# Up-projection and absorption of the latent queries in whole fp32, a moved rotary product, and new homes for head 0's values and head 1's keys

**Profile.** One profiled execution on the slowest core, in us unless ns is written; L12 is line 12 of the kernel. 1 busy time (PEld: TensorE's weight loads), 2 busy tenths in 40 slices (PEclk: granted clock), 3 DMA queues, 4 the chain that ended last, 5 costly groups with the idle time before them and its releaser, 6 DMA issues. The chain is left out here.

```text
span 704.7 us, 10979 instructions; the slowest of 8 cores (697.9 to 704.7 us)
## 1 busy us (share of the span) xinstructions
PE 666.7 (95%) x4254; PEld 579.8 (82%) x4254; DVE 501.0 (71%) x847; ACT 325.5 (46%) x511; POOL 100.3 (14%) x75
## 2 busy tenths in 40 slices
PE   4998999999999997799999989999999999999995
PEld 4886889989899896588888866766889998889994
DVE  5578989999997998376676658858766655555554
ACT  5665143743743475534334333422465444455443
POOL 2224212323323135230000011000000000000001
PEclk9998999999999999789999999999999999999998
DMA  7873423315323406445544140002836666666621
GB/s 181 257 225 95 120 65 90 96 60 155 94 61 95 151 17 168 105 111 118 128 101 92 31 149 1 1 0 64 292 111 229 203 187 199 185 190 191 184 89 60
DMA packets 71092, 87.26 MB, mean 124 GB/s; under 512 B 37368, under 2 KB 55608, under 8 KB 70392
## 3 DMA queue, kind: packets, MB, share of 16 engines
q1 hardware_dynamic: 71041, 86.57, 42.8%
HBM read 72.79 MB, written 13.80 MB: 123 GB/s over the span
## 5 line engine op out<-in xcount | busy, mean ns | idle before, releaser
L248 PE MATMUL psum<-k_work_hi,p_wk_hi 128*128 128x256 f32 (+1 forms) x384 | 110.6, 288 | 1.6 <-DVE p_wk_lo L531 1.4
L248 PE MATMUL psum<-k_work_hi,p_wk_lo 128*128 128x256 f32 (+1 forms) x384 | 107.8, 281 | 0.0
L248 PE MATMUL psum<-k_work_lo,p_wk_hi 128*128 128x256 f32 (+1 forms) x384 | 107.7, 280 | 0.0
L1834 DVE TENSOR_TENSOR c_w_lo<-k_w_raw,c_w_hi 128x1024 fp32r<-128x1024 f32 x48 | 58.5, 1222 | 31.1 <-ACT c_w_hi L1754 31.0
L248 PEld LDWEIGHTS psum<-k_work_hi,p_wk_hi 128*128 128x128 f32 (+1 forms) x384 | 69.3, 181 | 4.3 <-DVE p_wk_lo L531 3.8
L248 PEld LDWEIGHTS psum<-k_work_lo,p_wk_hi 128*128 128x128 f32 (+1 forms) x384 | 69.3, 181 | 0.5
L248 PEld LDWEIGHTS psum<-k_work_hi,p_wk_lo 128*128 128x128 f32 (+1 forms) x384 | 69.4, 181 | 0.0
L248 PE MATMUL psum<-k_value_hi,k_work_hi 128*128 128x512 f32 x128 | 52.7, 412 | 0.5 <-DVE p_sums_home L549 0.5
L248 PE MATMUL psum<-k_value_hi,k_work_lo 128*128 128x512 f32 x128 | 52.0, 406 | 0.0
L1754 ACT ACTIVATE c_w_hi<-k_w_raw 128x1024 fp32r<-128x1024 f32 x48 | 49.0, 1046 | 3.5 <-PEq L1480 3.1
L1948 PE MATMUL psum<-k_work_hi,c_w_hi 128*128 128x256 f32 x176 | 49.3, 280 | 0.5 <-DVE k_work_lo L1839 0.5
(11 more groups left out here) (284 smaller groups left out, 1899.9 us busy)
## 6 DMA issues: line engine op xcount, KB each, us to landing
k_w_raw<-w_ff SPq DMA_DIRECT2D x64, 512.0 KB, 4.4
k_work_raw<-x_t SPq DMA_DIRECT2D x32, 256.0 KB, 4.4
feat<-k_latt SPq DMA_DIRECT2D x32, 256.0 KB, 2.9
v_dram<-p_raw_rest SPq DMA_DIRECT2D x16, 256.0 KB, 3.4
k_w_raw<-w_o SPq DMA_DIRECT2D x8, 512.0 KB, 7.8
p_raw_rest<-w_kv SPq DMA_DIRECT2D x5, 612.0 KB, 5.7
p_wk_hi<-feat SPq DMA_DIRECT2D x4, 512.0 KB
p_wk_lo<-feat SPq DMA_DIRECT2D x4, 512.0 KB, 6.3
```

The costliest lines, as they stand in the source:

```text
L248: op = nc.tensor.matmul(out, w[i], a[j], start=start and k == 0, stop=stop and k == 2, skip_group_check=shared)
L1834: nc.vector.tensor_tensor(w_lo[i % RING], raw[:, i % RAW, :], w_hi[i % RING].bitcast(F32), ALU.subtract).then_inc(w_ready, 1)
```

**Old kernel.**

| what | value |
|---|---|
| median of 3 runs | 707.87 us (707.22 to 710.03) |
| the profiled execution's own time | 706.51 us |
| span of its slowest core, core 3 | 704.7 us |
| spans of the 8 cores | 697.9 to 704.7 us |
| PE busy | 666.7 us (95%), 4254 matmul records |
| DVE busy | 501.0 us (71%) |
| ACT busy | 325.5 us (46%) |
| POOL busy | 100.3 us (14%) |
| q1 DMA queue | 86.57 MB, 42.8% of 16 engines |

**Computes.**

```python
h = _rmsnorm(x, g_mix)                         # (2048, 1024)
p = h @ w_in      # fq, fk, fv (8 heads x 64), forget gates, q_lat 256, kv_lat 128, k_rope 32
# group A: softmax(fq fk^T / 8 + gate bias, causal) fv
# group B (latent attention):
cq = heads(_rmsnorm(q_lat, g_q) @ w_q_up)      # per head 64 plain and 32 rotary columns
q_mla = concat([cq[..., :64], _rope(cq[..., 64:], pos)])
ckv = heads(_rmsnorm(kv_lat, g_kv) @ w_kv_up)  # per head 64 key and 64 value columns
# softmax over chunks of 64 tokens, scale 1/sqrt(96), then w_o, residual, MLP, final norm
```

**Modification.**

1. **Whole fp32 for the latent queries.** `norm_query` writes one fp32 result, `ql_n`. `query_up` multiplies it with the raw `w_q_up` (16 matmuls in place of 48), and `absorb_heads` the fp32 `nq` with the raw `w_absorb` (8 in place of 24). The halves of all four operands go: ACT loses the copies of the raw `w_q_up` and `w_absorb` and keeps two scalings for `nq`, DVE loses a cast and three subtractions (two of them `nq`'s low halves, L734), POOL two subtractions (L380 and that of `w_absorb`).
2. **Order on PE.** The sum over the last latent block's squares moves ahead of the keys' second half. The rotary products move ahead of the last block's first half of values.
3. **Order on DVE, ACT and POOL.** The last latent block's variance and reciprocal move ahead of the second half of keys; ACT's root moves between the two key halves. POOL adds the rotary parts before it makes the low half of head 0 to 3's queries, and sets the ones beside the values at other places.
4. **Homes.** Even heads' values and odd heads' swap homes: head 0's go to the latent columns of `p_wk_hi`, free when the last latent columns are made; 14 of 16 tiles load early (12 before). Head 1's keys go to the second half of `k_work_hi` and `k_work_lo`, which holds block 7's activations. SP's program changes with that.

```diff
-    up_hi_flat, up_lo_flat = keep["work_hi"][:, W_UP:2 * W_UP], keep["work_lo"][:, W_UP:2 * W_UP]
-
-    up = [keep[k][:, W_UP:2 * W_UP].rearrange("p (i c) -> p i c", i=2) for k in ("work_hi", "work_lo")]
+    up = keep["work_raw"][:, :].rearrange("p (i c) -> p i c", i=2)
...
-        pool.wait_ge(up_high, 1)
-        nc.gpsimd.tensor_tensor(up_lo_flat, keep["work_raw"][:, :], up_hi_flat.bitcast(F32), ALU.subtract
-                                ).then_inc(up_ready, 1)
...
-        act.wait_ge(up_landed, 16)
-        act.wait_ge(v_done, 2 * (LAST - 1))
-        nc.scalar.activation(up_hi_flat, keep["work_raw"][:, :], ACT.Copy).then_inc(up_high, 1)
         latent_square(LAST)
         gates(LAST)
-        for b in range(2):
-            high_keys(LAST, b)
+        high_keys(LAST, 0)
         deviation(("lat", LAST))
+        high_keys(LAST, 1)
...
         read_keys(LAST, 0)
+        variance(("lat", LAST))
         gate_sums(LAST)
+        inverse(("lat", LAST), lat_n[:, :])
         read_keys(LAST, 1)
-        variance(("lat", LAST))
-        inverse(("lat", LAST), lat_n[:, :])
         norm_latent(LAST)
...
-        for b in range(2):
-            dve.wait_ge(plain_high, b + 1)
-            nc.vector.scalar_tensor_tensor(nq[1][:, cols(b, 2)], by_halves(k_ps[b]), MLA_K ** -0.5,
-                                           nq[0][:, cols(b, 2)].bitcast(F32), ALU.mult, ALU.subtract
-                                           ).then_inc(nq_ready, 1)
...
             for i in range(2):
-                op = product(out, [w[:, i, cols(m, P)] for w in up],
-                             [q[:, i, :] for q in (keep["ql_hi"], keep["ql_lo"])], i == 0, i == 1)
+                op = nc.tensor.matmul(out, up[:, i, cols(m, P)], ql_n[:, i, :], start=i == 0, stop=i == 1)
...
+                if n == LAST and b == 0:
+                    latent_sums(n)
...
             if n == LAST:
-                latent_sums(n)
+                pe.wait_ge(up_landed, 16)
+                pe.wait_ge(q_split, 1)
+                for t in range(2):
+                    for m in (2 * t, 2 * t + 1):
+                        last = query_up(rope_ps[t][:, m % 2, :], 4 + m)
+                    last.then_inc(rope_done, 1)
...
-    v_even = p.value_rest[:, 0:KT * V_COLS].bitcast(F32).rearrange("p (t d) -> p t d", d=V_COLS)
-    v_odd = wk_hi[:, :, COL_LAT:COL_LAT + 2 * V_COLS].bitcast(F32).rearrange("p c (t d) -> p c t d", t=2)
+    v_first = wk_hi[:, :, COL_LAT:COL_LAT + 2 * V_COLS].bitcast(F32).rearrange("p c (t d) -> p c t d", t=2)
+    v_second = p.value_rest[:, 0:KT * V_COLS].bitcast(F32).rearrange("p (t d) -> p t d", d=V_COLS)
...
+        sp.wait_ge(p.lm_done, LAST)
+        for t in range(2):
+            sp.wait_ge(p.v_stored[t], 16 * (LAST - 1))
+        EARLY = KT // 2 - 1
+        load_first_values(0, slice(0, EARLY), v_front_landed)
+
+        sp.wait_ge(p.v_done, 2 * (LAST - 1))
+        load_keys(1)
+        load_one(1)
...
-                last = product(out, [w[rows, h // 2, :] for w in absorb], [q[rows, h // 2, :] for q in nq], True, True)
+                last = nc.tensor.matmul(out, keep["absorb_raw"][rows, h // 2, :], p.nq[rows, h // 2, :], start=True, stop=True)
...
-        pe.wait_ge(p.nq_ready, 2)
-        pe.wait_ge(p.absorb_split, 1)
+        pe.wait_ge(p.plain_high, 2)
+        pe.wait_ge(p.absorb_landed, 16)
```

More of the change, by code:

```diff
@@ L106 @@
     nq: Any
-    absorb: Any
     value_part: Any
@@ L205, in project @@
     plain_done, plain_high = sem("plain_done"), sem("plain_high")
-    absorb_high, absorb_split = sem("absorb_high"), sem("absorb_split")
-    nq_ready = sem("nq_ready")
-    nq = [w[:, :, COL_LAT:COL_LAT + P].rearrange("p (m b) c -> p m b c", b=2) for w in (wk_hi, wk_lo)]
-    absorb = [keep[k][:, :, :].rearrange("p a b -> p (a b)").rearrange("p (m c) -> p m c", c=P) for k in ("ql_hi", "ql_lo")]
-    def by_halves(ps):
-        return ps[:, :, :].rearrange("p m (b c) -> p m b c", b=2)
+    nq, ql_n = sums_home[:, 0:4, :], sb("ql_n", [P, 2, OWN])
     q_chunk_done, k_done, lm_done, v_done = sem("q_chunk_done"), sem("k_done"), sem("lm_done"), sem("v_done")
@@ L843, in _ @@
                 latent_sums(n)
-        pe.wait_ge(up_ready, 1)
-        pe.wait_ge(var_done, ORDER["x", LAST] + 1)
-        for t in range(2):
-            for m in (2 * t, 2 * t + 1):
-                last = query_up(rope_ps[t][:, m % 2, :], 4 + m)
-            last.then_inc(rope_done, 1)
         pe.wait_ge(k_read, 2 * LAST)
@@ L1018, in load_one, with load_first_values, load_second_values @@
                          ).then_inc(one_landed[s], 16)
[L1020 to L1023 removed]
+        def load_first_values(h, pairs, landed):
             for t in range(2):
[L1025 removed]
+                sp.dma_start(v_first[:, pairs, t, 0:HD], v_dram[h, :, 2 * pairs.start + t:2 * pairs.stop:2, :]).then_inc(landed, 16)
+        def load_second_values(h):
+            sp.dma_start(v_second[:, :, 0:HD], v_dram[h]).then_inc(v_landed[1], 16)
         sp.wait_ge(p.q_sums_done, 1)
         sp.dma_start(max_masks[0], io["max_masks"][:, 0, :]).then_inc(masks_landed[0], 16)
[L1029 to L1030 removed]
         sp.wait_ge(p.k_done, 2 * LAST)
@@ L1099, in rotary_rest @@
             pool.wait_ge(qr_ready, half + 1)
-        low_queries(0)
-        for r in range(2):
-            add_rotary(r)
-        pool.wait_ge(p.rope_added, 2)
-        pool.wait_ge(p.absorb_high, 1)
-        nc.gpsimd.tensor_tensor(absorb[1], keep["absorb_raw"][:, :, :], absorb[0].bitcast(F32), ALU.subtract
-                                ).then_inc(p.absorb_split, 1)
-        pool.wait_ge(p.absorb_split, 1)
-        for r in range(2, 4):
+        pool.wait_ge(p.lm_done, LAST)
+        nc.gpsimd.memset(v_first[:, :, :, HD:], 1.0).then_inc(ones_set, 1)
+        pool.wait_ge(ones_set, 1)
+        pool.wait_ge(p.k_low, 2 * LAST)
+        for r in range(4):
             add_rotary(r)
         pool.wait_ge(p.rope_added, 4)
+        low_queries(0)
         pool.wait_ge(p.v_done, 2 * LAST)
-        nc.gpsimd.memset(v_even[:, :, HD:], 1.0).then_inc(ones_set, 1)
-        pool.wait_ge(ones_set, 1)
         rotary_rest(0)
-        pool.wait_ge(abs_done, 2)
-        nc.gpsimd.memset(v_odd[:, :, :, HD:], 1.0).then_inc(ones_set, 1)
+        nc.gpsimd.memset(v_second[:, :, HD:], 1.0).then_inc(ones_set, 1)
         heads = cols(1, GROUP)
@@ L1181, in _ @@
             act.wait_ge(p.plain_done, b + 1)
-            nc.scalar.activation(nq[0][:, cols(b, 2)], p.by_halves(p.plain_ps[b]), ACT.Copy, scale=MLA_K ** -0.5
+            nc.scalar.activation(p.nq[:, cols(b, 2), :], p.plain_ps[b][:, :, :], ACT.Copy, scale=MLA_K ** -0.5
                                  ).then_inc(p.plain_high, 1)
-        act.wait_ge(p.absorb_landed, 16)
-        nc.scalar.activation(absorb[0], keep["absorb_raw"][:, :, :], ACT.Copy).then_inc(p.absorb_high, 1)
         repeat_keys(0)
@@ L1281, in _ @@
     def _(pe):
-        def product(out, w, a, start, stop):
-            for k, (i, j) in enumerate(((0, 0), (0, 1), (1, 0))):
-                op = nc.tensor.matmul(out, w[i], a[j], start=start and k == 0, stop=stop and k == 2)
-            return op
         def score_chunk(x):
@@ L2059, in program @@
         hold("q_raw", [P, HEADS, OWN], F32)
-        hold("ql_hi", [P, 2, OWN], F32R)
-        hold("ql_lo", [P, 2, OWN], F32R)
         hold("work_hi", [P, 2 * KC * BT], F32R)
```

57 lines of the change are left out of this document (19 added, 38 removed).

**Effect.** The edit saved 0.88% of the run time.

The change takes 703.44 us (median of 6 runs, 701.62 to 715.75) where the kernel before takes 709.19 (6 runs, 707.22 to 711.79): a ratio of 0.9912, 95% interval 0.989 to 0.9934. The ratio leaves out the execution of 715.75 us, in which cores 0 to 3 had a mean granted clock of only 0.93 to 0.94. The forecast was 700.7. The profiled execution that follows took 704.18 us.

What follows compares the result with a forecast made beforehand. PE was taken as the bound, except for waits at 280 to 300 us. With A at 283.1 plus 13.6, B came at 296.7; core 4, slowest, gained 4.3 to 698.9, plus 1.8 gives 700.7 us (range 698.5 to 702.5).

Steps and rivals of the forecast that it cites:

- PE up to A: PE's work on core 3 before A: fp32 adds 1.24 us, waits go, A at 283.1, 4.6 us earlier.
- A: Mark on PE's timeline: the transposition at 287.75 us on core 3 of the kernel before.
- DVE: DVE before the first maxima: 2.8 us go with POOL's subtraction; free at 275.3, leading PE by 0.8 us.
- Keys of head 0: Load ahead of the first scores: store at 263.4, load 268.0, landing 274.2; PE asks at 276.1.
- the wait moves to these keys: Rival at the first scores: head 0's keys land at 279, or DVE is late; 703.6 us, chance 0.20.
- the last rival: Head 0's keys share the engines with SP's later loads, land at 281.7, PE idles 5.6 us; 713.2 us, chance 0.05.
- Absorption: Four fp32 products per group of four heads: 0.2 to 1.1 us more; taken as 0, at most 0.8.
- Mark A to B: Stretch from A to B: 13.6 us with the low clock, from 16.3 on core 3; head 1's keys issued earlier.
- B: Mark on PE's timeline: the transposition at 304.07 us on core 3 before; behind it the program is unchanged.
- the clock doesn't fall: Rival between A and B: full clock, so the stretch takes 10.8 us; 697.9 us in all, chance 0.24.
- The sum: Whole kernel: core 3's B at 296.7, 7.4 us earlier; core 4 slowest at 698.9; plus 1.8 gives 700.7 us.
- What B gains the core gains: Behind B the program is unchanged, so a core's end moves by as much as its B.

Runs made afterwards that it cites:

- e5: The change again, unchanged, in a later comparison with the kernel before: 700.91 us against 708.6, ratio 0.9895.
- e8: As e1, with ACT's copy and POOL's subtraction of `w_q_up` made and not used: core spans 2.4 us below the kernel before.
- e1: Part 1 (whole fp32) alone on the kernel before, with old order and homes: core spans 5.3 us below the kernel before.
- e2: Part 2 and part 3's order of DVE and ACT alone on the kernel before: core spans 3.4 us below it.
- e3: The change with head 1's keys loaded late, behind the last value product: core spans 6.7 us below the kernel before.
- e12: The change with head 0's values and head 1's keys both loaded late, after the last value product: core spans 5.4 us below the kernel before.
- e4: The change with the old order on PE, DVE and ACT: core spans 6.9 us below the kernel before.
- e11: The change with each of the 16 query products made twice: core spans 0.1 us above the kernel before.
- e6: The change with ACT's high halves of absorbed queries and first two exponentials ahead of its rotary query copies: 699.13 us, ratio 0.9865 to the kernel before.
- e7: The change with nine reductions added on DVE ahead of its first reading of maxima: 709.62 us, ratio 1.0011 to the kernel before.

**Why the prediction was right, step by step.**

*PE up to A.* Worked out as 283.1 for core 3. By the same working the new latent sum starts at 256.0 (262.12 - 0.44 - 48 x 0.118), so A stands 27.1 us behind it; e5 shows 27.0 on all eight cores. In the first trace core 3 took 28.2, because of the 0.81 seen above. The fp32 product was taken as 0.437 and measured 0.432.

*DVE.* The gain of 2.8 us from POOL's subtraction, taken from one coincidence in time, is shown by e8. DVE free at 275.3: 275.05. The stall did come back at the last latent's subtraction, as the Trainium skill, GPSIMD Engine Reference, Specifications, had it, with 1.57 us where an undisturbed one takes about 0.42, and cost PE nothing. One reading was off: PE was to ask for its first score product six value products behind the plain ones, but the program puts nine there. PE asks 0.6 us later than worked out, and DVE's lead is 1.8 us in e5 and not 0.8; the slip was on the safe side. What the prediction lacked is how little the new order mattered: it wrote DVE's lead down to both together. With part 1 alone (e1) DVE is 1.0 us late and PE doesn't wait, as the two banks cover it; the lead that the order brings gains nothing.

*Keys of head 0.* Store 263.4, load 268.0, landing 274.2 worked out; store 263.53, load 267.01, and at 275.70 ACT found them there. The rivals in which the wait moves to these keys, or they share the engines with what SP issues behind them, both fell: no core waited, and the low keys of head 0, behind them in the queue, landed 6.4 to 8.3 us after their issue where it was 6.9 to 8.2 before. That the wait for these keys was at stake shows in e2, where DVE stays late and all cores wait for them. The sum of the last rival held a slip: core 4 ends at 703.2 + 6.7, with the 1.8 us at 711.7 and not 713.2; it would still have been slower.

*Absorption.* Bound 0.2 to 1.1 us more, taken as 0. From its first product to the next product behind it a group takes 1.06 us at full clock (core 4 of e5), where it took 0.92 (the window of 0.94 in the earlier trace rows ends within the group's last product): 0.14 more, a little below the low end.

*Mark A to B.* Here the reason was half right. The wait for head 1's keys went everywhere, but the prediction gave the earlier issue of these keys as the reason, and e3 and e12 show that the early load of head 0's values does it without that. And 13.6 us "with the low clock in it" was not the usual case: six cores of e5 kept 1.00 and took 11.0, as the rival "the clock doesn't fall" put it with 10.8. Both hold at once, and the time is that of the slowest core. In e5 the clock fell on two cores, 0 and 3; below their spans stand the marks of core 3:

```profile
core 0: 698.9 us, clock 0.982
...
core 3: 698.6 us, clock 0.984
```

```profile
281.54 0.38 PE L1279 MATMUL psum<-k_ident,f_neg_max 128*1 128x128 f32 x2 [0.20 <-DVE f_neg_max L1208]
...
295.04 0.61 PE L1279 MATMUL psum<-k_ident,f_neg_max 128*1 128x128 f32 x2
```

These are its two longest spans, with 13.7 and 13.5 us from A to B. That 698.9 is also the span that the forecast gave to the slowest core is partly luck: it was worked out for core 4 from a B at 296.7, and core 0 reached B 0.9 us earlier and lost as much behind it. In the five executions with this wait of 0.6 to 1.0 us (both traces of the change, e3, e4, e11) the clock fell to 0.50 on 13 of 40 cores, and in four of the five on at least one; in e11 on none. So the rival in which the clock doesn't fall can come true with the wait in place, and its 0.24 is not shown to be wrong.

*The sum.* "What B gains the core gains" held only on the average of the core spans. B comes 6.6 us earlier on the mean of the eight cores (301.2 to 294.6, both in the first trace and in e5), but the mean way from B to the end was 400.2 us before, 402.8 in the first trace of the change and 401.6 in e5. Behind B it is the granted clock that differs and not the program: cores that keep 1.00 from B to the end take 399.0 to 401.5 in all kernels traced, and core 7 of the first trace, which took 404.9, shows 0.88 from 500 to 520. Two kernels with the program of the change behind B, e6 and e7, take 400.4 on the mean, so the change doesn't bring these stretches; why one execution has more of them than another stays open. On the chip of e1 to e4 the mean clock of whole cores was 0.91 or 0.95 in most executions, with the kernel before as with all others.

The first median, 703.44, lies above the forecast's own range (698.5 to 702.5) and next to the 703.6 of the rival in which the wait moves. It is not that rival, since no core waited for head 0's keys. What was off is the base: the forecast took 5.8 us off the profiled execution, 706.51, while the kernel before had a median of 709.19 in this comparison, 2.7 more; the medians differ by 5.75 us. The prediction named that choice, and its reason for the lower base, that the waits vary between cores, was not tested. That 5.8 and 5.75 lie so near is partly luck too, as the interval of the ratio allows 4.7 to 7.8 us, and in the later comparison the medians differ by 7.7.

**What to carry to other kernels.**

Price a wait on PE with the clock behind it: 3.5 us of waiting cost 5.0 to 6.4 here, so a short idle time in a thin stretch can be worth more than its length, and of eight cores one where the clock falls tends to set the time, as in e5. When work is dropped from an idle-looking engine, ask whom it held up: POOL was 14% busy, yet its one subtraction made DVE, and through DVE PE, late. A load that seems late may have its cure in what stands ahead of it in the queue.
